# First half of weight chunk 0 issued from ScalarE's queue, a wait split in two, u made by ScalarE, the result stored in three pieces

## The chip, the cores and the metric

The kernel runs on the 8 cores of one Trainium2 chip, as one program on all of them. Each core computes 128 of the 1024 tokens and reads all the weights itself, about 75 MB; nothing is exchanged between cores. The metric is the time of the slowest core, in microseconds (us). The four cores 0 to 3 lie on one die, 4 to 7 on the other.

## What is computed

```python
u = rmsnorm(x, norm_g)
b_a, c_a, x_a, z_a, val, gate, z_b, q, z_x, g_a, g_b, g_x = split(u @ w_in)      # 12 blocks of 1024 columns
y_a = (silu(z_a) * b_a * causal_dwconv3(c_a * x_a)) @ w_out_a
y_b = (silu(z_b) * silu(layernorm(causal_dwconv31(val * sigmoid(gate)) + bias))) @ w_out_b
k, v = split(rmsnorm(mem, mem_norm_g) @ w_kv)                                    # 256 memory rows
y_x = (silu(z_x) * softmax(q k^T / 16) v) @ w_out_x                              # 4 heads of 256
h = x + (sigmoid(g_a) * y_a + sigmoid(g_b) * y_b + sigmoid(g_x) * y_x) @ w_o
out = rmsnorm(h, final_g)
```

## The kernel before

**Tiling.** The weights come as 72 chunks of 1 MB (128 partitions x 2048 float32), in the order of `CHUNK_ORDER`: eight chunks alternate gate and val (chunk 0 is the first of gate, chunk 7 the last of val), then g_a (8, 9), k (10, 11), g_a (12, 13), k (14, 15), v and q in turns (16 to 23), then c_a, x_a, z_a and the rest, and the chunks of w_o last. The products keep float32 precision from reduced-precision matmuls: a chunk is split into a high part `w_hi` (ScalarE, L569, a copy that rounds) and a low part `raw_low` (VectorE, L812, the chunk minus its high part), and TensorE multiplies the high part by the high and low parts of u (L1164 for gate and val, L1128 and L1129 elsewhere), then the low part by the high part of u (L1170 or L1134). The chunks of c_a and x_a are not split: they are multiplied by u itself (L1181).

**Four queues of work.** SyncE (SP) issues all loads in the order written. ScalarE (ACT) and VectorE (DVE) work through lists written out by hand; `round_to(c)` on ScalarE and `split_to(c)` on VectorE make all the parts up to chunk c, and semaphores tie the engines together (`hi_done`, `lo_done`, `chunk_done`). Raw chunks lie in 8 slots, high parts in 4.

**The opening.** SP issues the loads of x with the gains, of the 30 rows that precede the core's tokens (`halo_rows`, for the convolution), of chunk 0 in two halves, and of chunks 1 to 5, then the memory, chunk 6, the parameters and chunk 7. The rows are normalised and transposed on TensorE, ScalarE makes the high part of u (L603) and VectorE the low part (L851). Chunk 0 alone is split in halves: VectorE makes the high part of its first half (L858) and both low parts (L862, and L829 for the second), ScalarE the high part of the second half (L609). TensorE starts the low products of chunk 0 when both low parts are there.

**Gate and val.** `pair_chunk` multiplies chunks 0 to 7. After each, ScalarE copies one half of the result (L636, L644) and VectorE adds the other (L894, L901), which gives `glu` (L904). Ahead of the gate of pair 2, ScalarE's list has the high parts of chunks 6 and 7; behind it come two blocks of mem_hi (L627) and VectorE's mem_lo (L882). When the last `glu` is there, VectorE joins `u` from its two parts in one instruction (L907), and ScalarE begins the convolution over 31 taps.

**The convolution.** ScalarE starts it with 8 products with bias (L549), and multiplies 19 more taps, 8 products each (L555); VectorE adds the products of a tap with one instruction (L785) and does 11 taps itself (L801, ordered behind L549). `PER_CHUNK` says how many products ScalarE (first number) and VectorE (second) do behind each chunk; for chunk 10 the first 8 of ScalarE's count are the L549. `tile_ready(kind, n, ahead)` lets ScalarE run `ahead` chunks past the end of a tile before it turns to that tile's result, here the sigmoid of g_a (L652).

**The end.** Columns 0 to 383 of the result are scaled and stored by ScalarE (L762, L764), columns 384 to 1023 scaled by VectorE (L1109) and stored by SP (L514). The last residual sum on VectorE is the third instruction of L1087.

Of the kernel before, what the change touches and what calls it, by code (L numbers as in the profile page):

```python
# [16 lines left out]
D = 1024  # L17
S = 1024
MEM = 256
KB = D // P  # L20
# [99 lines left out]
CONV_FROM = CHUNK_AT["k", 0, 0]  # L120
PER_CHUNK = {"g_a": (4, 2), "k": (9, 6), "v": (8, 4), "q": (3, 1), "c_a": (8, 5), "x_a": (8, 5), "z_a": (3, 1)}
PER_CHUNK_LATER = (4, 2)
# [15 lines left out]
WARM_UP = 19  # L138
ACT_COLS = 384

F32 = mybir.dt.float32
# [11 lines left out]
def build(nc, x_own, x_halo, mem, mem_channels, weights, params, final_g, out):  # L153
# [3 lines left out]
    with ctx:  # L157
# [195 lines left out]
        def sem(name):  # L353
            return ctx.enter_context(nc.semaphore(name))


        raw_loaded = [sem(f"raw_loaded{s}") for s in range(RAW_SLOTS + len(LATE_SLOTS))]
        first_half_hi = sem("first_half_hi")
        hi_done = sem("hi_done")
        lo_done = sem("lo_done")  # L360
# [19 lines left out]
        u_lo_done = sem("u_lo_done")  # L380
        u_joined = sem("u_joined")

# [98 lines left out]
        def _(sp):  # L481
# [14 lines left out]

            sp.dma_start(raw[:, 0, first_half], weights[0][:, first_half]).then_inc(first_half_loaded, 16)
            sp.dma_start(raw[:, 0, second_half], weights[0][:, second_half]).then_inc(raw_loaded[0], 16)
# [13 lines left out]
            sp.dma_start(final_gain[:], final_g.to_broadcast([P, D])).then_inc(final_loaded, 16)  # L512
            sp.wait_ge(out_ready[1], 1)
            sp.dma_start(out[:, ACT_COLS:D], out_rows[:, ACT_COLS:D]).then_inc(out_stored, 16)  # L514
            sp.wait_ge(out_stored, 16)

# [17 lines left out]
        @block.scalar  # L534
        def _(act):
            rounded = [0]
            multiplied = [0]
# [68 lines left out]
            for f in range(KB // 2):  # L606
                u_round(f)
            act.wait_ge(raw_loaded[0], 16)
            act.activation(w_hi[:, 0, second_half], raw[:, 0, second_half], ACT.Copy).then_inc(hi_done, 1)  # L609
            rounded[0] = 1  # L610
            round_to(1)

            def mem_norm():
# [36 lines left out]
            for n in range(2):  # L650
                tile_ready("g_a", n)
                act.activation(merged[:, half(n)], one_bank("g_a", n), ACT.Sigmoid).then_inc(g_a_done, 1)  # L652
                tile_ready("k", n)
                act.activation(in_two(k_hi, n), two_banks("k", n), ACT.Copy).then_inc(k_hi_done, 1)
                if n == 1:
                    mem_norm()
# [111 lines left out]
        def _(dve):  # L768
# [90 lines left out]
            for f in range(1, KB // 2):  # L859
                u_rest(f)  # L860
            dve.wait_ge(first_half_hi, 1)
            dve.tensor_tensor(w_lo(0)[:, first_half], raw[:, 0, first_half], w_hi[:, 0, first_half].bitcast(F32),  # L862
                              ALU.subtract)
            low_part(w_lo(0)[:, second_half], raw[:, 0, second_half], w_hi[:, 0, second_half], hi_done, 1, lo_done)
# [22 lines left out]
            for j in range(PAIRS):  # L887
# [8 lines left out]
                if j >= 2:  # L896
# [8 lines left out]
            split_to(CHUNK_AT["g_a", 0, 0] + 1)  # L905
            dve.wait_ge(u_lo_done, KB)
            dve.tensor_tensor(u[:], u_hi[:, :, HALO - HALO_A:WIN].bitcast(F32), u_lo[:, :, HALO - HALO_A:WIN].bitcast(F32),  # L907
                              ALU.add).then_inc(u_joined, 1)

# [180 lines left out]
            def gained(i):  # L1090
# [17 lines left out]
            dve.wait_ge(out_gained, 3)  # L1108
            dve.tensor_scalar(out_rows[:, ACT_COLS:D], out_rows[:, ACT_COLS:D], out_rstd, None,  # L1109
                              ALU.mult).then_inc(out_ready[1], 1)  # L1110

        @block.tensor
        def _(pe):
# [36 lines left out]
            def pair_chunk(kind, j, before=None):  # L1150

                c = CHUNK_AT[(kind, *HALVES[j])]
                slot = SPLIT_AT[c] % SPLIT_SLOTS
                if before:
                    pe.wait_ge(first_half_hi, 1)
                else:
                    pe.wait_ge(hi_done, SPLIT_AT[c] + 1)
                for at in range(KB):
                    if before:
                        before(at)  # L1160
                    for b in range(PAIR):
                        cols = slice((at * PAIR + b) * P, (at * PAIR + b + 1) * P)
                        into = main[:, pair_banks(kind, j).start + b, 0:2 * WIN]
                        pe.matmul(into, w_hi[:, slot, cols], u_parts[:, at, :], start=at == 0, stop=False)  # L1164
                pe.wait_ge(lo_done, SPLIT_AT[c] + 1)
                for at in range(KB):
                    for b in range(PAIR):
                        cols = slice((at * PAIR + b) * P, (at * PAIR + b + 1) * P)
                        into = main[:, pair_banks(kind, j).start + b, 0:WIN]
                        last = pe.matmul(into, w_lo(c)[:, cols], u_hi[:, at, :], start=False, stop=at == KB - 1)  # L1170
                last.then_inc(chunk_done, 1)
# [95 lines left out]

            for j in range(PAIRS):
                if j >= 2:
                    pe.wait_ge(val_summed, j - 1)  # L1270
# [32 lines left out]
            for j in range(PAIRS):  # L1303
                if j == 0:
                    pe.wait_ge(u_joined, 1)
                    pe.wait_ge(mem_row_done, 1)
# [177 lines left out]
```

## Time and profile before

| | |
|---|---|
| median of 3 runs | 278.54 us (278.46 to 278.74) |
| the profiled execution | 276.62 us; span 274.8 us on its slowest core, 3 |
| spans of cores 0 to 7 | 274.6, 274.7, 274.6, 274.8, 274.7, 274.6, 274.3, 274.7 us |
| mean granted TensorE clock, share of 2.4 GHz | 0.996, 0.988, 0.992, 0.995, 0.996, 0.993, 0.994, 0.988 |
| busy on core 3 | TensorE 96%, VectorE 89%, ScalarE 81%, GpSimd 5% |
| moved on core 3 | 79.71 MB, 290 GB/s over the span |

The span runs from the first to the last instruction of a core; the execution's own time is 1.8 us longer. Three engines and the transfers are all busy above four fifths, so the busy shares alone do not say which of them sets the end. The views that do are the waits (who stood idle for whom), the timeline of one engine (is there a hole in it, and what ended the hole), and the same event read on several cores.

### The profile page before, as it was taken

What the parts mean: (1) busy time and instruction counts of PE and PEld (TensorE: products, weight loads), DVE (VectorE), ACT (ScalarE), POOL (GpSimd) and SP (SyncE); (2) the same over time, 40 slices, a digit from 0 to 9 for tenths busy, and PEclk for the clock granted to TensorE, in tenths of its full rate; (3) what the DMA queues carried; (4) which work ended last, traced back from release to release, by engine and by line L of the source; (5) the groups of instructions that cost most, each with busy time, mean ns of one, the idle gap of its engine ahead of it and who ended that gap; (6) DMA issues with size and microseconds to landing.
All of it is one profiled execution on the core that took longest, in us unless ns stands there. A gap on an engine that the chain in (4) does not pass through costs nothing.

```text
span 274.8 us, 4127 instructions; the slowest of 8 cores (274.3 to 274.8 us)
## 1 busy us (share of the span) xinstructions
PE 263.6 (96%) x1558; PEld 230.6 (84%) x1558; DVE 245.8 (89%) x291; ACT 222.5 (81%) x343; POOL 12.5 (5%) x10
## 2 busy tenths in 40 slices
PE   8889999999999999999999999999999999999991
PEld 8689999898987887899999888888787888887881
DVE  2776769999999999999999999999898987999974
ACT  4759669699999999799979787679979978775362
POOL 1000000000000000000000000000000052054000
PEclk9999999999999999999999999999999999999997
DMA  6999999999997776889999999978999999999101
GB/s 148 357 321 354 327 354 331 346 345 347 339 337 254 258 269 198 285 290 303 267 317 317 316 318 309 322 269 231 327 327 357 330 337 346 348 336 332 54 0 76
DMA packets 11728, 79.71 MB, mean 290 GB/s; under 512 B 1311, under 2 KB 1567, under 8 KB 2493
## 3 DMA queue, kind: packets, MB, share of 16 engines
q1 hardware_dynamic: 11565, 79.26, 86.7%
q8 instruction: 12, 0.20, 0.3%
q10 hardware_dynamic: 144, 0.20, 0.2%
q14 instruction: 7, 0.06, 0.1%
HBM read 78.93 MB, written 0.52 MB: 289 GB/s over the span
## 4 chain that ended last, share of the span: by engine, by line
DVE 42%; issue 18%; ACT 15%; PE 10%; DMA 10%; SPq 3%; DVEq 0%; ACTq 0%
DVE raw_low L812 17%; DMA raw<-weights 10%; DVE conv_b L785 8%; ACT w_hi L569 6%; DVE conv_b L801 5%; PE main L1134 2%; PE main L1128 2%; PE main L1129 2%; ACT tap_products L555 2%; SPq L492 2%; DVE conv_a L937 1%; ACT conv_b L711 1%; ACT conv_b L549 1%; DVE v_lo L923 1%; DVE raw_low_after_taps L812 1%
## 5 line engine op out<-in xcount | busy, mean ns | idle before, releaser
L812 DVE TENSOR_TENSOR raw_low<-raw,w_hi 128x2048 fp32r<-128x2048 f32 x57 | 130.7, 2313 | 5.8 <-ACT w_hi L569 5.8
L569 ACT ACTIVATE w_hi<-raw 128x2048 fp32r<-128x2048 f32 x57 | 107.8, 1909 | 13.9 <-PE main L1134 8.3
L1128 PE MATMUL main<-w_hi,u_parts 128*128 128x512 f32 x128 | 51.2, 400 | 0.0
L1129 PE MATMUL main<-w_hi,u_parts 128*128 128x512 f32 x128 | 50.3, 393 | 0.0
L555 ACT ACTIVATE tap_products<-glu,param 128x128 f32<-128x128 f32 x152 | 47.1, 391 | 3.7 <-DVE conv_b L785 3.6
L1134 PE MATMUL main<-raw_low,u_parts 128*128 128x512 f32 x120 | 32.9, 396 | 0.5 <-DVE raw_low L812 0.4
L1181 PEld LDWEIGHTS main<-u,raw 128*128 128x128 f32 x256 | 29.2, 191 | 0.4
L1181 PE MATMUL main<-u,raw 128*128 128x130 f32 x256 | 29.3, 275 | 0.0
L1128 PEld LDWEIGHTS main<-w_hi,u_parts 128*128 128x128 f32 x128 | 24.1, 188 | 5.1
L1129 PEld LDWEIGHTS main<-w_hi,u_parts 128*128 128x128 f32 x128 | 24.1, 188 | 5.0
L1134 PEld LDWEIGHTS main<-raw_low,u_parts 128*128 128x128 f32 x120 | 22.4, 188 | 6.4 <-DVE raw_low L812 1.4
L801 DVE SCALAR_TENSOR_TENSOR conv_b<-glu,param,conv_b 128x128 f32<-128x128 f32 x88 | 25.3, 346 | 1.9
L785 DVE TENSOR_TENSOR conv_b<-conv_b,tap_products 128x1024 f32<-128x1024 f32 x19 | 23.2, 1219 | 0.9
L1164 PE MATMUL main<-u_parts,w_hi 128*128 128x316 f32 x128 | 20.5, 311 | 1.3 <-DVE w_hi L858 1.1
L1164 PEld LDWEIGHTS main<-u_parts,w_hi 128*128 128x128 f32 x128 | 18.6, 188 | 1.7 <-DVE w_hi L858 1.2
L1170 PE MATMUL main<-u_parts,raw_low 128*128 128x158 f32 x128 | 15.4, 273 | 1.1 <-DVE raw_low L829 1.1
L1170 PEld LDWEIGHTS main<-u_parts,raw_low 128*128 128x128 f32 x128 | 15.1, 191 | 1.4 <-DVE raw_low L829 1.4
L526 POOL TENSOR_TENSOR y_b_lo<-conv_b,y_b_hi 128x512 fp32r<-128x512 f32 x2 | 5.2, 2625 | 221.6 <-ACT y_b_hi L735 221.6
L1195 PE MATMUL main<-mem_hi,w_hi 128*128 128x256 f32 x64 | 15.1, 279 | 0.0
L1196 PE MATMUL main<-mem_lo,w_hi 128*128 128x256 f32 x64 | 15.1, 279 | 0.0
L1128 PE MATMUL main<-w_hi,mem_hi 128*128 128x512 f32 x32 | 12.8, 401 | 0.6 <-ACT merged L652 0.6
L1129 PE MATMUL main<-w_hi,mem_lo 128*128 128x512 f32 x32 | 12.6, 395 | 0.0
(212 smaller groups left out, 397.0 us busy)
## 6 DMA issues: line engine op xcount, KB each, us to landing
raw<-weights SPq DMA_DIRECT2D x65, 1024.0 KB, 13.4
raw_after_a<-weights SPq DMA_DIRECT2D x3, 1024.0 KB, 15.4
raw_after_taps<-weights SPq DMA_DIRECT2D x3, 1024.0 KB, 16.3
raw<-weights SPq DMA_DIRECT2D x2, 512.0 KB, 8.4
mem_columns<-mem_channels SPq DMA_DIRECT2D x1, 1024.0 KB, 23.2
mem_rows<-mem SPq DMA_DIRECT2D x2, 512.0 KB, 20.0
x_gains<-x_own SPq DMA_DIRECT2D x1, 520.0 KB, 4.3
final_gain<-final_g SPq DMA_DIRECT2D x1, 512.0 KB, 17.4
```

What stands on the lines that cost most here:

```text
L555: act.activation(tap_products[:, tap % 2, c, :], window, ACT.Copy, scale=weight).then_inc(tap_multiplied, 1)
L569: act.activation(w_hi[:, m % SPLIT_SLOTS, :], raw_chunk(n), ACT.Copy).then_inc(hi_done, 1)
L785: dve.tensor_tensor(conv_b[:], conv_b[:], tap_products[:, tap % 2, :, :], ALU.add).then_inc(tap_added, 1)
L801: dve.scalar_tensor_tensor(out=conv_b[:, c, :], in0=glu[:, c, tap:tap + TOK], scalar=param[:, at:at + 1], in1=conv_b[:, c, :], op0=ALU.mul ...
L812: dve.tensor_tensor(w_lo(n), raw_chunk(n), w_hi[:, m % SPLIT_SLOTS, :].bitcast(F32), ALU.subtract).then_inc(lo_done, 1)
L1128: pe.matmul(into, rows_hi[:, at, rows], hi, start=at == 0, stop=False)
L1129: pe.matmul(into, rows_lo[:, at, rows], hi, start=False, stop=False)
L1134: last = pe.matmul(into, rows_hi[:, at, rows], lo, start=False, stop=at == KB - 1)
L1164: pe.matmul(into, w_hi[:, slot, cols], u_parts[:, at, :], start=at == 0, stop=False)
L1170: last = pe.matmul(into, w_lo(c)[:, cols], u_hi[:, at, :], start=False, stop=at == KB - 1)
L1181: last = pe.matmul(into[:, b, :], raw_chunk(c)[:, cols], u[:, at, :], start=at == 0 and b == 0, stop=at == KB - 1 and b == PAIR - 1)
L1195: pe.matmul(into, hi, mem_hi[:, at, :], start=at == 0 and b % 2 == 0, stop=False)
```

## The change

Five things change.

1. The load of the first half of chunk 0 leaves SP's list and becomes the first instruction of ScalarE's, ahead of its first table load.
2. TensorE's low products of chunk 0 wait in two steps: the first 8 for a new semaphore `first_half_lo`, which VectorE raises after L862, the other 8 for `lo_done`.
3. `u` is made by ScalarE, straight from the transposed rows in the matmul banks, in 8 activations of 128x130 (`u_itself`), four ahead of the high part of chunk 1 and four behind it. VectorE's L907 goes. TensorE waits for all 8 before the gate of pair 1, which overwrites those banks.
4. ScalarE does 8 products instead of 9 behind each of the four chunks of k and 9 instead of 8 behind each of v; and it turns to the second tile of g_a after 2 chunks past its end, not 3.
5. VectorE scales columns 384 to 1023 in two instructions of 320 columns, and SP stores each by itself.

```diff
-PER_CHUNK = {"g_a": (4, 2), "k": (9, 6), "v": (8, 4), ...
+PER_CHUNK = {"g_a": (4, 2), "k": (8, 6), "v": (9, 4), ...
+RIGHT_COLS = (slice(ACT_COLS, ACT_COLS + 320), slice(ACT_COLS + 320, D))
...
             sp.dma_start(halo_rows[0:HALO, :], x_halo).then_inc(halo_loaded, 16)
-            sp.dma_start(raw[:, 0, first_half], weights[0][:, first_half]).then_inc(first_half_loaded, 16)
             sp.dma_start(raw[:, 0, second_half], weights[0][:, second_half]).then_inc(raw_loaded[0], 16)
...
-            sp.wait_ge(out_ready[1], 1)
-            sp.dma_start(out[:, ACT_COLS:D], out_rows[:, ACT_COLS:D]).then_inc(out_stored, 16)
-            sp.wait_ge(out_stored, 16)
+            for i, cols in enumerate(RIGHT_COLS):
+                sp.wait_ge(out_ready[1], i + 1)
+                sp.dma_start(out[:, cols], out_rows[:, cols]).then_inc(out_stored, 16)
+            sp.wait_ge(out_stored, 2 * 16)
...
         def _(act):
+            act.dma_start(raw[:, 0, first_half], weights[0][:, first_half]).then_inc(first_half_loaded, 16)
...
+            def u_itself(f):
+                act.wait_ge(u_lo_done, 2 * f + 2)
+                for i in range(2):
+                    at = 2 * f + i
+                    act.activation(u[:, at, :], u_turned(f)[:, i * WIN + HALO - HALO_A:(i + 1) * WIN], ACT.Copy,
+                                   scale=gains[:, at:at + 1]).then_inc(u_done, 1)
...
             rounded[0] = 1
+            u_itself(0)
+            u_itself(1)
             round_to(1)
+            u_itself(2)
+            u_itself(3)
...
-                tile_ready("g_a", n)
+                tile_ready("g_a", n, 3 - n)
...
             dve.tensor_tensor(w_lo(0)[:, first_half], raw[:, 0, first_half], w_hi[:, 0, first_half].bitcast(F32),
-                              ALU.subtract)
+                              ALU.subtract).then_inc(first_half_lo, 1)
...
-            dve.wait_ge(u_lo_done, KB)
-            dve.tensor_tensor(u[:], u_hi[:, :, HALO - HALO_A:WIN].bitcast(F32), u_lo[:, :, HALO - HALO_A:WIN].bitcast(F32),
-                              ALU.add).then_inc(u_joined, 1)
...
-            dve.tensor_scalar(out_rows[:, ACT_COLS:D], out_rows[:, ACT_COLS:D], out_rstd, None,
-                              ALU.mult).then_inc(out_ready[1], 1)
+            for cols in RIGHT_COLS:
+                dve.tensor_scalar(out_rows[:, cols], out_rows[:, cols], out_rstd, None, ALU.mult).then_inc(out_ready[1], 1)
...
-                pe.wait_ge(lo_done, SPLIT_AT[c] + 1)
+                pe.wait_ge(first_half_lo if before else lo_done, SPLIT_AT[c] + 1)
                 for at in range(KB):
+                    if before and at == KB // 2:
+                        pe.wait_ge(lo_done, SPLIT_AT[c] + 1)
...
             for j in range(PAIRS):
+                if j == 1:
+                    pe.wait_ge(u_done, KB)
```

VectorE around the end of gate and val (`glu` is the last one, the `raw_low` behind it belong to chunks 10 and 11, `conv_b<-glu` are its own taps), before:

```order
L901 TENSOR_TENSOR val<-main,val 128x316
L904 TENSOR_TENSOR glu<-val,gate 128x316
L907 TENSOR_TENSOR u<-u_parts 128x1040
L812 TENSOR_TENSOR raw_low<-raw,w_hi 128x2048
L801 SCALAR_TENSOR_TENSOR conv_b<-glu,param,conv_b 128x128 x6
L812 TENSOR_TENSOR raw_low<-raw,w_hi 128x2048
L785 TENSOR_TENSOR conv_b<-conv_b,tap_products 128x1024
```

and with the change:

```order
L915 TENSOR_TENSOR val<-main,val 128x316
L918 TENSOR_TENSOR glu<-val,gate 128x316
L826 TENSOR_TENSOR raw_low<-raw,w_hi 128x2048
L815 SCALAR_TENSOR_TENSOR conv_b<-glu,param,conv_b 128x128 x6
L826 TENSOR_TENSOR raw_low<-raw,w_hi 128x2048
L799 TENSOR_TENSOR conv_b<-conv_b,tap_products 128x1024
```

Only the joining of u went; the six taps and the first add of products stand where they stood.

ScalarE from the last `w_hi` of gate and val's stretch (chunk 10) to the sigmoid of g_a's second tile (the second `merged<-main`), before:

```order
L569 ACTIVATE w_hi<-raw 128x2048
L549 ACTIVATE conv_b<-glu,param 128x128 x8
L555 ACTIVATE tap_products<-glu,param 128x128
L569 ACTIVATE w_hi<-raw 128x2048
L555 ACTIVATE tap_products<-glu,param 128x128 x9
...
L654 ACTIVATE k_hi<-main 128x1024
L569 ACTIVATE w_hi<-raw 128x2048
L555 ACTIVATE tap_products<-glu,param 128x128 x9
L569 ACTIVATE w_hi<-raw 128x2048
L555 ACTIVATE tap_products<-glu,param 128x128 x8
L652 ACTIVATE merged<-main 128x512
```

and with the change:

```order
L572 ACTIVATE w_hi<-raw 128x2048
L552 ACTIVATE conv_b<-glu,param 128x128 x8
L572 ACTIVATE w_hi<-raw 128x2048
L558 ACTIVATE tap_products<-glu,param 128x128 x8
...
L668 ACTIVATE k_hi<-main 128x1024
L572 ACTIVATE w_hi<-raw 128x2048
L558 ACTIVATE tap_products<-glu,param 128x128 x8
L666 ACTIVATE merged<-main 128x512
L572 ACTIVATE w_hi<-raw 128x2048
L558 ACTIVATE tap_products<-glu,param 128x128 x9
```

The high part of chunk 11 comes one product earlier, and the sigmoid stands one chunk and its products earlier.

## Rows read from the trace of the kernel before

**Rows 1.** The page's first part: TensorE's busy time and weight loads, core 3.

```profile
PE 263.6 (96%) x1558; PEld 230.6 (84%) x1558; DVE 245.8 (89%) x291; ACT 222.5 (81%) x343; POOL 12.5 (5%) x10
```

**Rows 2.** TensorE's waits, core 3: us in total, times, longest.

```profile
PE main L1134 <- DVE raw_low L812: 0.6, 2, 0.4
PE main L1128 <- ACT merged L652: 0.6, 1, 0.6
PE main L1134 <- DVE raw_low_after_a L812: 0.5, 1, 0.5
```

**Rows 3.** Timeline, opening, core 3: start us, us, instructions, [idle before <-releaser].

```profile
5.37 1.21 DVE L836 CUSTOM_DVE_ANT_0 halo_squares<-halo_rows 30x1024 f32<-30x1024 f32 x1 [4.33 <-DMA halo_rows<-x_halo]
...
10.68 2.90 PE L1164 MATMUL main<-u_parts,w_hi 128*128 128x316 f32 x16 [1.09 <-DVE w_hi L858]
...
12.28 1.21 DVE L862 TENSOR_TENSOR raw_low<-raw,w_hi 128x1024 fp32r<-128x1024 f32 x1
...
13.44 1.91 ACT L569 ACTIVATE w_hi<-raw 128x2048 fp32r<-128x2048 f32 x1 [1.41 <-DMA raw<-weights]
14.68 2.02 PE L1170 MATMUL main<-u_parts,raw_low 128*128 128x158 f32 x16 [1.10 <-DVE raw_low L829]
```

**Rows 4.** Timeline of TensorE, core 7: its first products.

```profile
12.02 4.07 PE L1164 MATMUL main<-u_parts,w_hi 128*128 128x316 f32 x16 [1.18 <-DVE w_hi L858]
```

**Rows 5.** Timelines of ScalarE, chunk 7's high part: cores 3, 6 and 7.

```profile
36.49 1.92 ACT L569 ACTIVATE w_hi<-raw 128x2048 fp32r<-128x2048 f32 x1 [2.23 <-DMA raw<-weights]
...
35.88 1.92 ACT L569 ACTIVATE w_hi<-raw 128x2048 fp32r<-128x2048 f32 x1 [1.66 <-DMA raw<-weights]
...
36.25 1.92 ACT L569 ACTIVATE w_hi<-raw 128x2048 fp32r<-128x2048 f32 x1 [1.68 <-DMA raw<-weights]
```

**Rows 6.** Timelines of VectorE, last residual sum: cores 3, 6 and 7.

```profile
269.30 0.42 DVE L1087 TENSOR_TENSOR x_gains<-main,x_gains 128x256 f32<-128x256 f32 x1 [0.17 <-PE main L1229]
...
268.72 0.42 DVE L1087 TENSOR_TENSOR x_gains<-main,x_gains 128x256 f32<-128x256 f32 x1 [0.17 <-PE main L1229]
...
269.44 0.42 DVE L1087 TENSOR_TENSOR x_gains<-main,x_gains 128x256 f32<-128x256 f32 x1 [0.17 <-PE main L1229]
```

**Rows 7.** Timeline of VectorE, core 3: chunk 7's low part, first add, next wait.

```profile
41.15 2.28 DVE L812 TENSOR_TENSOR raw_low<-raw,w_hi 128x2048 fp32r<-128x2048 f32 x1
...
51.58 1.23 DVE L907 TENSOR_TENSOR u<-u_parts 128x1040 f32<-128x1040 f32 x1
52.73 2.28 DVE L812 TENSOR_TENSOR raw_low<-raw,w_hi 128x2048 fp32r<-128x2048 f32 x1
...
57.02 2.29 DVE L812 TENSOR_TENSOR raw_low<-raw,w_hi 128x2048 fp32r<-128x2048 f32 x1 [0.43 <-ACT w_hi L569]
59.23 1.22 DVE L785 TENSOR_TENSOR conv_b<-conv_b,tap_products 128x1024 f32<-128x1024 f32 x1
...
199.08 2.29 DVE L812 TENSOR_TENSOR raw_low_after_taps<-raw_after_taps,w_hi 128x2048 fp32r<-128x2048 f32 x1 [1.15 <-ACT w_hi L569]
```

**Rows 8.** Timeline of ScalarE, core 3: start of the convolution, chunk 11's high part.

```profile
51.69 3.20 ACT L549 ACTIVATE conv_b<-glu,param 128x128 f32<-128x128 f32 x8 [2.43 <-DVE glu L904]
...
55.09 1.90 ACT L569 ACTIVATE w_hi<-raw 128x2048 fp32r<-128x2048 f32 x1
56.90 2.73 ACT L555 ACTIVATE tap_products<-glu,param 128x128 f32<-128x128 f32 x9
```

**Rows 9.** Stretches, core 3: busy PE, PEld, DVE, ACT, POOL, clock, DMA share, GB/s.

```profile
4.00:8.00 4.00, 4.00 (x30) 4.00 (x29) 2.29 (x6) 2.40 (x6) 0.00 (x0) 1.00 0.93 158
8.00:36.00 28.00, 25.63 (x195) 24.54 (x194) 20.92 (x23) 18.89 (x24) 0.00 (x0) 1.00 1.00 344
```

**Rows 10.** Issue of the left store (timeline), then both stores' DMA view (KB, us to landing).

```profile
271.51 0.37 ACTq L764 DMA_DIRECT2D out<-out_rows  x1
...
out<-out_rows SPq DMA_DIRECT2D x1, 320.0 KB, 2.5
out<-out_rows ACTq DMA_DIRECT2D x1, 192.0 KB, 2.9
```

More of the change, by code:

```diff
@@ L120 @@
 CONV_FROM = CHUNK_AT["k", 0, 0]
-PER_CHUNK = {"g_a": (4, 2), "k": (9, 6), "v": (8, 4), "q": (3, 1), "c_a": (8, 5), "x_a": (8, 5), "z_a": (3, 1)}
+PER_CHUNK = {"g_a": (4, 2), "k": (8, 6), "v": (9, 4), "q": (3, 1), "c_a": (8, 5), "x_a": (8, 5), "z_a": (3, 1)}
 PER_CHUNK_LATER = (4, 2)
@@ L358, in build @@
         first_half_hi = sem("first_half_hi")
+        first_half_lo = sem("first_half_lo")
         hi_done = sem("hi_done")
@@ L380, in build @@
         u_lo_done = sem("u_lo_done")
-        u_joined = sem("u_joined")
+        u_done = sem("u_done")
         mem_squared = sem("mem_squared")
@@ L1304, in _ @@
                 if j == 0:
-                    pe.wait_ge(u_joined, 1)
+                    pe.wait_ge(u_done, KB)
                     pe.wait_ge(mem_row_done, 1)
```

## The prediction

> **What bounds the kernel now.** The page comes first, and it misleads: TensorE is busy for 263.6 of 274.8 us [rows 1], so every microsecond won on it would seem to count. The view of its waits speaks against that. On core 3, past the opening, it stands idle for 0.6, 0.6 and 0.5 us, each time for a part that VectorE or ScalarE delivers late [rows 2]. An engine with such holes is fed by others; where it starts does not decide where it ends.
>
> The same event on several cores settles it. Core 7 begins its first products at 12.02 us, core 3 at 10.68 [rows 3, 4], 1.3 us apart, and the spans differ by 0.1 us the other way. What does predict the end is the moment at which ScalarE can round chunk 7, for which it waits on the transfer: 36.49 us on core 3, 35.88 on core 6, 36.25 on core 7 [rows 5]. From there to the last residual sum [rows 6] it is 269.30 - 36.49 = 232.8 us on core 3, 268.72 - 35.88 = 232.8 on core 6, and 233.2 on core 7. The five other cores give 232.8 as well. So on seven of eight cores the end is the landing of chunk 7 plus a constant. The timeline shows why: behind chunk 7's high part ScalarE makes the copies of gate and the blocks of mem_hi, VectorE adds and makes mem_lo, and from its low part of chunk 7 at 41.15 us [rows 7] VectorE runs to its wait of 1.15 us ahead of 199.08 without a hole but one, 0.43 us at 57.02, where it waits for the high part of chunk 11 [rows 7]. TensorE, with its three waits, hangs on this chain.
>
> **The change, part by part,** against the profiled execution (276.62 us, span 274.8).
>
> *The split wait.* The high products of chunk 0 end at 10.68 + 2.90 = 13.58 us, the low part of the first half at 12.28 + 1.21 = 13.49, and TensorE starts the low products at 14.68 [rows 3]. It can do 8 of 16 in 2.02 / 2 = 1.0 us from 13.6 on, and the other 8 from 14.68: chunk 0 ends 1.0 us earlier. On the path this is worth 0. TensorE arrives earlier at parts that VectorE delivers no sooner, and its three waits grow by what it won. The cover is the chain through chunk 7; were it gone, the gain would be 1.0 us.
>
> *u on ScalarE.* Eight activations of 128x130. The nearest rows are the products of 128x128: 2.73 / 9 = 0.30 us in a row, and 3.20 / 8 = 0.40 with a bias [rows 8]. Four of them, 1.2 to 1.6 us, lie in the 1.41 us in which ScalarE waits for chunk 1 [rows 3], so chunk 1 is rounded at most 0.2 us late. The other four end at about 15.35 + 1.2 = 16.6, near the end of chunk 0's products, so the copy of gate (L636) queued behind them is not held. Nor is TensorE: its new wait is before chunk 2. Cost 0; at worst 0.2 us on work that has over 2 us of slack before chunk 7.
>
> *u off VectorE.* This takes 1.23 us [rows 7] out of the very engine whose chain sets the end, and is the term to be careful with. Without it the low part of chunk 10 ends at 53.9 us rather than 55.0. Next in VectorE's list are six taps that wait for the 8 products with bias on ScalarE. These start at 51.69, when `glu` is there, and end at 54.89 [rows 8]. `glu` stands ahead of the removed instruction and moves not at all. So the taps start at 54.9 as before, and 1.0 us of the gain turns into a new hole. Worth 0.0, at most 0.1.
>
> *One product fewer ahead of chunk 11.* ScalarE rounds chunk 11 at 54.8 instead of 55.09, so VectorE's hole of 0.43 shrinks by 0.3 and the low part ends at 59.0. But then VectorE's add needs eight products, and one fewer is done by now: 56.60 + 7 x 0.30 + 0.39 = 59.1 us. It starts at 59.1 and not at 59.23 [rows 7, 8]. This is the first gain on the chain: 0.13 us, between 0.1 and 0.3. From there VectorE has no hole up to 199 us, so it reaches the end.
>
> *The sigmoid of g_a earlier.* The wait of 0.6 us [rows 2] goes. What is late next is the low part of chunk 16 from VectorE. Worth 0 beyond the 0.13.
>
> *The load from ScalarE's queue.* The bytes ahead of chunk 7 are the same, on the same engines; only their order changes. Between 4 and 8 us these engines are 93% busy [rows 9], so 0.3 us is idle, and about 0.2 us more before 4 us. A second list ready from the start can fill at most 0.5 us, and chunk 7 lands by that much earlier; or it fills nothing. Near the lower end, since the holes are also start-up: 0.2 us.
>
> *Three stores.* Now the left store is issued at 271.51 and lands 2.9 us later; the right one is issued ahead of it and takes 2.5, so it lands at least 0.4 us earlier [rows 10]. The left one ends the kernel. The second right store comes one issue (0.37 us, as the left one's) after the first, which itself starts some 0.2 us sooner: it lands at about the old time of the left one. Worth 0, between -0.1 and +0.3.
>
> Sum: 0.13 + 0.2 = 0.33 us less: 276.3 us for a profiled execution, and with the same distance to the median, 278.54 - 0.33 = 278.2.
>
> **The rivals.**
>
> *A shorter slow opening (277.5).* The transfers move 158 GB/s from 4 to 8 us and 344 GB/s after [rows 9], with the engines busy both times: 4 x (1 - 158/344) = 2.2 us is lost there. If the slowness belongs to the first pieces of the weights, it now begins some 1.5 us earlier, under the load of x, and ends earlier. Half of the loss won back is 1.1 us; chunk 7 and the end follow it: 278.54 - 0.13 - 1.0 = 277.4 to 277.5. For it speaks that full rate begins just when chunk 0 is through; against it, that the engines are shared, so what x loses it takes from the same budget.
>
> *TensorE does set the end (276.7).* Then the 1.0 us of chunk 0 and the 0.6 us wait add up, and part of the others: 278.54 - 1.8. Against it stand cores 3 and 7.
>
> *The opening becomes too late (279.4).* The first half now competes with the halo rows, and VectorE's first long instruction waits for these (5.37 us [rows 3]), with all of u queued behind it: the reciprocals, x_normed, the transposes and both parts. 512 KB at 158 GB/s is 3.3 us. If the halo lands that much later, the first product starts at 14.0. Of this 1.0 us is won back by the split wait, and TensorE's later waits, 0.6 + 0.6 + 0.5 = 1.7 us [rows 2], absorb more; 0.6 us is left. If in addition the clock falls while TensorE has nothing to do (core 7's 16 products take 4.07 us and core 3's 2.90, its mean clock is 0.988 against 0.995), it is 1.2 us more: +0.6 to +1.8, say 0.9. It decides once the first product starts later than 10.68 + 1.0 + 1.7 = 13.4 us. Against it: core 7 bears 1.3 us unharmed.
>
> The Trainium skill bears on this ("DMA: Bandwidth & Descriptors", Queues, rings and completion order): each of the 16 engines takes turns between SP's and ScalarE's rings a packet of several descriptors at a time. By that, x would still go first and the halo behind the half chunk, which is this rival's late halo. The same page (Rules for kernel authors) says that spreading loads over queues saves only issue time; by that the 0.2 us of the sum would be 0, and the time 278.4. No row here has two rings active at the start.
>
> *The change does nothing (278.5).* All terms are within 0.1 us of zero and chunk 7 lands when it did.
>
> **How the numbers follow.** The forecast as summed 0.42, a shorter slow opening 0.20, TensorE 0.05, too late 0.20, nothing 0.13. The forecast by itself is 277.9 to 278.6. Leaving out TensorE's case and the far ends of the two at the sides, 8 in 10 lie in 277.4 to 279.2. The measurement can tell 0.2%, 0.56 us: below 278.0 is faster, above 279.1 slower. Faster: 0.20 x 0.9 + 0.05 + a tenth of the forecast's case, 0.27. Slower: most of the late case, 0.18. Same: 0.55.
>
> **What would show it.** In the changed profile: VectorE idle for about 1 us ahead of its taps at 55 us, for ScalarE; the wait at chunk 11 near 0.1; TensorE's low products of chunk 0 in two groups; its wait for L652 gone and those for low parts larger; and 232.7 us from the rounding of chunk 7 to the last residual sum on most cores. If this distance stays and the rounding comes 1 us earlier, the first rival is right. If the distance is longer and TensorE has no waits after 20 us, the late opening is. If the distance shrinks by over 0.5 us, the chain is not what I take it for, and the prediction fails there.

## The result: 280.3 us, slower, and the profile after

| | before | changed |
|---|---|---|
| median | 278.50 us (278.18 to 278.74, 4 runs) | 280.32 us (280.21 to 280.44, 4 runs) |
| ratio, with 95% interval | | 1.0056 (1.0039 to 1.0074) |
| profiled execution, span of its slowest core | 276.62 us, 274.8 us | 280.36 us, 278.3 us |
| mean of the eight spans | 274.6 us | 276.6 us |
| first product of chunk 0, cores 0 to 7 | 10.2 to 12.0 us | 14.3 to 16.5 us |

The predicted 278.2 us and its whole range, 277.4 to 279.2, are missed by over 1 us. The profiled execution of the kernel before was 1.9 us below its own median, which is why the two profiled executions lie 3.7 us apart (their spans 3.5) and the medians 1.8. The mean span grew by 2.0 us. (The quotient of the two medians is 1.0065, inside the interval.)

The page of the changed kernel, core 7: the busy line that answers to [rows 1], and the first line of the chain that ended last. In the kernel before this chain was 42% VectorE and 10% TensorE.

```profile
PE 265.5 (95%) x1558; PEld 234.0 (84%) x1558; DVE 244.9 (88%) x291; ACT 224.9 (81%) x351; POOL 12.5 (4%) x10
...
PE 76%; DVE 10%; ACT 5%; issue 4%; DMA 3%; SPq 0%; DVEq 0%; ACTq 0%
```

TensorE's waits on core 7 (us in total, times, longest), the answer to [rows 2]:

```profile
PE main L1257 <- DVE x_normed L855: 5.3, 1, 5.3
PE main L1251 <- DVE ones L846: 1.1, 1, 1.1
PE turn L1222 <- DVE merged L1076: 0.4, 1, 0.4
PE main L1175 <- DVE w_hi L872: 0.3, 1, 0.3
PE main L1145 <- DVE raw_low L826: 0.2, 1, 0.2
```

In the kernel before, core 3 had one more wait past the opening than [rows 2] shows:

```profile
PE turn L1209 <- DVE merged L1065: 0.4, 1, 0.4
```

So 2.1 us of waits past the opening have shrunk to 0.6 (the 0.4 and the 0.2 of the lines above), and a new one of 5.3 us stands in the opening. The timeline of core 7 there, against [rows 3, 4], shows whose it is:

```profile
0.74 0.38 SPq L496 DMA_DIRECT2D x_gains<-x_own  x1
0.75 0.41 ACTq L538 DMA_DIRECT2D raw<-weights  x1
1.17 0.49 SPq L497 DMA_DIRECT2D halo_rows<-x_halo  x1
...
9.30 1.06 ACT L589 ACTIVATE x_squares<-x_gains 128x1024 f32<-128x1024 f32 x1 [6.61 <-DMA x_gains<-x_own]
10.78 1.21 DVE L850 CUSTOM_DVE_ANT_0 halo_squares<-halo_rows 30x1024 f32<-30x1024 f32 x1 [9.75 <-DMA halo_rows<-x_halo]
12.75 1.09 PE L1257 MATMUL main<-ident,x_normed 128*128 128x128 f32 x4 [5.32 <-DVE x_normed L855]
...
16.35 4.58 PE L1175 MATMUL main<-u_parts,w_hi 128*128 128x316 f32 x16 [0.35 <-DVE w_hi L872]
17.90 1.17 ACT L615 ACTIVATE u<-main,x_gains 128x130 f32<-128x130 f32 x4
17.95 1.22 DVE L876 TENSOR_TENSOR raw_low<-raw,w_hi 128x1024 fp32r<-128x1024 f32 x1
18.91 1.96 ACT L572 ACTIVATE w_hi<-raw 128x2048 fp32r<-128x2048 f32 x1
...
20.73 2.53 PE L1183 MATMUL main<-u_parts,raw_low 128*128 128x158 f32 x16
```

Both x and the halo are late (read from where ScalarE's squares and VectorE's halo squares can start): on the eight cores x lands at 8.2 to 9.9 us (before: 4.3 to 6.3) and the halo at 9.0 to 11.2 (4.8 to 6.8). In the mean that is 3.7 us for x and 4.3 us for the halo. The DMA view of core 7 (KB, us from issue to landing) has the three loads that share the start:

```profile
x_gains<-x_own SPq DMA_DIRECT2D x1, 520.0 KB, 8.5
raw<-weights ACTq DMA_DIRECT2D x1, 512.0 KB, 9.3
...
halo_rows<-x_halo SPq DMA_DIRECT2D x1, 120.0 KB, 9.6
```

On core 3 of the kernel before x took 4.3 us and the halo 4.2. The first half of chunk 0, issued 1 us sooner than before, lands at 8.4 to 10.1 us instead of 9.2 to 10.2, so it gains hardly anything. The windows that answer to [rows 9], core 7: the engines' rate in 4 to 8 us is again low with the DMA engines fully busy, and this time x lies in that stretch.

```profile
4.00:8.00 4.00, 3.42 (x27) 3.23 (x25) 0.00 (x0) 0.00 (x0) 0.00 (x0) 1.00 1.02 176
8.00:36.00 28.00, 22.79 (x146) 21.84 (x147) 18.09 (x25) 20.68 (x34) 0.00 (x0) 0.82 0.99 332
```

Chunk 7 on ScalarE and the last residual sum, core 3 of the changed kernel, the answer to [rows 5, 6]: 271.88 - 37.73 = 234.15 us, where it was 232.81.

```profile
37.73 1.92 ACT L572 ACTIVATE w_hi<-raw 128x2048 fp32r<-128x2048 f32 x1 [0.53 <-DMA raw<-weights]
...
271.88 0.42 DVE L1098 TENSOR_TENSOR x_gains<-main,x_gains 128x256 f32<-128x256 f32 x1 [0.17 <-PE main L1242]
```

What is constant now starts elsewhere. From the end of chunk 0's products to the last residual sum it is 249.4 to 249.5 us on cores 0, 2, 4 and 6 of the changed kernel, 249.7 to 250.1 on the rest (core 7: 273.07 - 23.26 = 249.8), while the kernel before had 251.1 to 252.6. The shortest, 249.4 us, also comes back in the experiments below, and I take it for TensorE's own pace from there; the kernel before then had 1.6 to 3.2 us to spare.

### The profile page after: what moved, and what is told of

The parts are those of the page before. It is cut to its first block, busy times and chain, and to the rows that moved or that the text cites. A ratio compares the mean times of both kernels' runs of the same rounds, so it can differ in the third digit from the quotient of the medians.

```text
span 278.3 us, 4137 instructions; the slowest of 8 cores (275.3 to 278.3 us)
## 1 busy us (share of the span) xinstructions
PE 265.5 (95%) x1558; PEld 234.0 (84%) x1558; DVE 244.9 (88%) x291; ACT 224.9 (81%) x351; POOL 12.5 (4%) x10
## 4 chain that ended last, share of the span: by engine, by line
PE 76%; DVE 10%; ACT 5%; issue 4%; DMA 3%; SPq 0%; DVEq 0%; ACTq 0%
PE main L1145 13%; PE main L1139 13%; PE main L1140 13%; PE main L1194 10%; PE main L1175 8%; PE main L1183 5%; DVE raw_low L826 4%; DMA halo_rows<-x_halo 3%; PE main L1209 3%; PE main L1215 3%; PE main L1208 3%; ACT w_hi L572 2%; PE turn L1222 1%; ACT conv_b L725 1%; DVE raw_low_after_taps L826 1%
## 5 line engine op out<-in xcount | busy, mean ns | idle before, releaser
L1175 PE MATMUL main<-u_parts,w_hi 128*128 128x316 f32 x128 | 22.2, 330 | 0.5 <-DVE w_hi L872 0.3
L1175 PEld LDWEIGHTS main<-u_parts,w_hi 128*128 128x128 f32 x128 | 20.5, 206 | 0.7 <-DVE w_hi L872 0.5
L1183 PEld LDWEIGHTS main<-u_parts,raw_low 128*128 128x128 f32 x128 | 15.9, 199 | 0.0
L1208 PE MATMUL main<-mem_hi,w_hi 128*128 128x256 f32 x64 | 15.1, 280 | 0.0
L1209 PE MATMUL main<-mem_lo,w_hi 128*128 128x256 f32 x64 | 15.1, 279 | 0.0
L1139 PE MATMUL main<-w_hi,mem_hi 128*128 128x512 f32 x32 | 12.7, 398 | 0.0
L1140 PE MATMUL main<-w_hi,mem_lo 128*128 128x512 f32 x32 | 12.7, 396 | 0.0
## 6 DMA issues: line engine op xcount, KB each, us to landing
raw_after_a<-weights SPq DMA_DIRECT2D x3, 1024.0 KB, 16.5
raw<-weights SPq DMA_DIRECT2D x1, 512.0 KB, 10.1
```

Of the source, the lines that this page charges most:

```text
L1139: pe.matmul(into, rows_hi[:, at, rows], hi, start=at == 0, stop=False)
L1140: pe.matmul(into, rows_lo[:, at, rows], hi, start=False, stop=False)
L1208: pe.matmul(into, hi, mem_hi[:, at, :], start=at == 0 and b % 2 == 0, stop=False)
L1209: pe.matmul(into, hi, mem_lo[:, at, :], start=False, stop=False)
```

## The experiments

Each was timed against the kernel before on its own chip (277.5 to 278.0 us there), so the ratios are what compares. "Distance" is from the start of chunk 7's high part to the last residual sum.

**1. Undo the load alone.** The changed kernel with

```diff
-            act.dma_start(raw[:, 0, first_half], weights[0][:, first_half]).then_inc(first_half_loaded, 16)
...
             sp.dma_start(halo_rows[0:HALO, :], x_halo).then_inc(halo_loaded, 16)
+            sp.dma_start(raw[:, 0, first_half], weights[0][:, first_half]).then_inc(first_half_loaded, 16)
```

> The changed kernel with one part undone: the load of the first half of chunk 0 is back in SP's list, third, behind x_gains and halo_rows. Theory 1 (the second ring puts half a chunk beside x and the halo rows, in the stretch where the transfers are slow, and the late opening makes TensorE the bound): x_gains is on the chip at about 5 us again, the first product starts at 10 to 12 us, and the time falls from 280.3 to 278.4 us, with the chunk 7 rounding to the last residual sum at 232.7 us. Rival, theory 2 (what costs is the other edits, u on ScalarE and the shifted products): the time stays near 280.3 us.

277.8 us, ratio 0.9997 (0.9975 to 1.0019). First product at 10.3 to 12.7 us, x at 4.5 to 7.0. The loss is gone with this one line. (The expected 278.4 us belongs to the other chip's median of 278.5; the ratio agrees with it.) The distance is 232.4 on six cores and 232.6 on two. Core 1:

```profile
38.30 1.92 ACT L572 ACTIVATE w_hi<-raw 128x2048 fp32r<-128x2048 f32 x1 [2.33 <-DMA raw<-weights]
...
270.64 0.42 DVE L1098 TENSOR_TENSOR x_gains<-main,x_gains 128x256 f32<-128x256 f32 x1 [0.17 <-PE main L1242]
```

**2. The load alone.** The kernel before with the two lines of the diff that move it, and nothing else.

> The kernel before with this one part of the change alone: the first half of chunk 0 issued as ScalarE's first instruction. Theory 1: the opening is as late as in the changed kernel, first product at 14 to 16 us, and the time is 280.3 to 281.3 us (up to 1.0 us more than with the whole change, since TensorE is the bound and lacks the split wait). Theory 2: 278.5 us.

280.15 us, ratio 1.0087 (1.0065 to 1.0108): the whole loss. x lands at 7.3 to 9.8 us, the first product starts at 13.8 to 16.5.

**3. The same order on one queue.** The kernel before, with the half chunk ahead of x in SyncE's list:

```diff
+            sp.dma_start(raw[:, 0, first_half], weights[0][:, first_half]).then_inc(first_half_loaded, 16)
             sp.dma_start(x_gains[:], x_own).then_inc(own_loaded, 16)
```

> The kernel before, all loads on SP's one ring, but the first half of chunk 0 ahead of x_gains and halo_rows. It separates the order of the bytes from the second ring. If the bytes matter (theory 1 in its wide form): x_gains lands 1.5 to 4 us later than in the kernel before and the time is between 278.8 and 280.5 us. If the second ring by itself does the harm: below 278.8 us, since there is only one.

280.28 us, ratio 1.0082 (1.0056 to 1.0108). So no second queue is needed for a loss of this size; 512 KB ahead of x on SyncE's own queue do it too. Two of its cores, 0 and 2, start early enough (13.4 and 13.2 us) and keep the distance of 232.81; the six that start at 15.1 to 16.5 have 234.1 to 234.8. In this run the limit lies between 13.4 and 15.1 us.

**4. The load from ScalarE's queue, but behind x.** The changed kernel, its load moved behind ScalarE's wait for x:

```diff
-            act.dma_start(raw[:, 0, first_half], weights[0][:, first_half]).then_inc(first_half_loaded, 16)
...
             act.wait_ge(own_loaded, 16)
+            act.dma_start(raw[:, 0, first_half], weights[0][:, first_half]).then_inc(first_half_loaded, 16)
```

> The changed kernel with the load still on ScalarE's ring, but issued only when x_gains has landed. Two rings are active, only not while x is under way. Theory 1: x_gains lands at about 5 us, the time is 278.4 us, up to 278.9 if the half chunk now comes late. If a second ring slows the transfers whenever it is used: above 279.5 us.

282.61 us, ratio 1.0166 (1.0141 to 1.0192), and the 278.4 to 278.9 us expected by theory 1 are missed by 4 us. x is early again, 4.5 to 6.2 us, but the half chunk lands at 15.5 to 17.6. On core 0 it is issued at 6.17 us, when SyncE has issued the second half, chunks 1 to 5 and mem_columns. TensorE's first products on core 0 wait for it through VectorE (the view ends at 22 us and holds 14 of the 16):

```profile
17.47 0.69 DVE L872 CAST w_hi<-raw 128x1024 fp32r<-128x1024 f32 x1 [5.90 <-DMA raw<-weights]
18.22 4.06 PE L1175 MATMUL main<-u_parts,w_hi 128*128 128x316 f32 x14 [7.17 <-DVE w_hi L872]
```

The other queue did not bring it ahead of them. By its number alone the result falls in the expectation's other branch, a second queue that slows the transfers whenever it is used, and the run does not rule a share of that out: in 8 to 18 us core 0 moved 301 GB/s, against 359 in the kernel before (and 296 in experiment 3, which has one queue). How much of the late landing is the loads in front and how much the lower rate was not separated. What it does show is that a first product at 16.3 to 18.3 us costs, though x is early.

**5 and 6. The date of the first product, with the loads as they were.** The kernel before with all loads as they were, but two (then four) useless squares of x ahead of the real one:

```diff
+            for i in range(2):
+                act.activation(x_squares[:], x_res, ACT.Square, accum_out=sumsq[:, 0:1]).then_inc(again, 1)
+                act.wait_ge(again, i + 1)
```

> The kernel before with two useless squares of x ahead of the real one on ScalarE (1.07 us each and a wait), all loads as before: the first product comes 2.2 to 2.6 us later, at 12.4 to 14.5 us, and nothing else changes. Theory (TensorE had 1.9 us to spare on the tightest core and 3.1 us on core 3): +0 to +0.6 us, 278.2 to 279.0. Rival, that a late opening is paid from the first microsecond: +2.3 us, 280.6. Rival, that the cost of the changed kernel is in the memory system and not in the date of the first product: 278.2.

277.89 us, ratio 1.0011 (0.9998 to 1.0023), first product at 12.2 to 14.1 us. 2 us of delay are nearly free. The four cores that start at 12.2 to 12.8 us keep the distance of 232.8; on the four that start at 13.6 to 14.1 it is already 233.0 to 234.3. With the 13.4 us of experiment 3 this puts the limit near 13.5 us, for chunk 7 at 36 to 37 us.

> The same with four useless squares: the first product 4.4 to 5 us later, at 14.6 to 17 us, as in the changed kernel (14.3 to 16.5), with all loads as before. Theory: TensorE's path decides on every core; end of chunk 0 + 249.5 gives +2.3 to +3.0 us on the latest core, 280.5 to 281.3, no waits of TensorE after 22 us, and 234.1 us or more from chunk 7's rounding to the last residual sum. If the date of the first product isn't the cause: 278.2 to 278.8.

280.35 us, ratio 1.0097 (1.0080 to 1.0115), first product at 14.8 to 16.6 us; the distance is 234.1 to 234.9 on all cores. The timeline of its core 3 has the pattern of the changed kernel with x landed at 5.9 us:

```profile
5.91 1.06 ACT L588 ACTIVATE x_squares<-x_gains 128x1024 f32<-128x1024 f32 x1 [3.67 <-DMA x_gains<-x_own]
...
12.97 1.09 PE L1248 MATMUL main<-ident,x_normed 128*128 128x128 f32 x4 [5.44 <-DVE x_normed L845]
...
16.57 4.58 PE L1168 MATMUL main<-u_parts,w_hi 128*128 128x316 f32 x16 [0.34 <-DVE w_hi L862]
20.95 2.53 PE L1174 MATMUL main<-u_parts,raw_low 128*128 128x158 f32 x16
```

So a late opening alone is enough for the whole loss, with no load moved. What it holds besides the date is the lower clock that comes with it: 0.79 to 0.86 in 12 to 36 us on its eight cores, much as in the changed kernel.

**7 and 8. Is chunk 7's landing what bounds the kernel before?** The megabyte of mem_columns is loaded behind chunk 7, in the kernel before and in the changed one with its load back on SyncE's queue:

```diff
-            sp.dma_start(mem_columns[:], mem_channels).then_inc(mem_channels_loaded, 16)
             load(MEMORY_AT)
             sp.dma_start(param[:], params).then_inc(param_loaded, 16)
-            for c in range(MEMORY_AT + 1, MEMORY_ROWS_AT):
+            load(MEMORY_AT + 1)
+            sp.dma_start(mem_columns[:], mem_channels).then_inc(mem_channels_loaded, 16)
+            for c in range(MEMORY_AT + 2, MEMORY_ROWS_AT):
```

> The kernel before, with one change: the 1 MB of mem_columns is loaded behind chunk 7 instead of ahead of chunk 6, so chunk 7 should land about 3 us earlier (1 MB at the 344 GB/s of rows 9). Theory (the opening sets TensorE's own path, which ends 249.4 to 249.8 us after the end of chunk 0's products in every core of the changed kernel that had no waits; the landing of chunk 7 sets the other path, 232.8 us long; the later of the two decides): on core 7 of the kernel before TensorE's path would end at 18.05 + 249.5 = 267.6 us where the last residual sum stood at 269.44, so removing the landing gives 1.5 to 2 us: 276.5 to 277.2 us, TensorE without waits between 22 and 252 us. Rival, that 232.8 us is a chain of its own that starts elsewhere (chunk 8 or later, or ScalarE's work as such): no more than 0.3 us, 278.0 to 278.5.

276.45 us, ratio 0.9958 (0.9944 to 0.9972): 1.2 us faster than the kernel before. Core 3, with its blocks of mem_hi and its rounding of chunk 8 between:

```profile
33.13 1.92 ACT L570 ACTIVATE w_hi<-raw 128x2048 fp32r<-128x2048 f32 x1 [0.92 <-DMA raw<-weights]
...
38.15 1.71 ACT L628 ACTIVATE mem_hi<-mem_columns,x_gains 128x256 fp32r<-128x256 f32 x4 [2.78 <-DMA mem_columns<-mem_channels]
40.44 1.92 ACT L570 ACTIVATE w_hi<-raw 128x2048 fp32r<-128x2048 f32 x1 [0.58 <-DMA raw<-weights]
...
268.80 0.42 DVE L1088 TENSOR_TENSOR x_gains<-main,x_gains 128x256 f32<-128x256 f32 x1 [0.17 <-PE main L1230]
```

Chunk 7 comes 3.4 us earlier than in [rows 5], the end 0.5 us earlier than in [rows 6]; the distance is now 235.7 us there and 234.2 to 234.8 elsewhere, so chunk 7 no longer leads. The expectation that TensorE would then have no wait between 22 and 252 us was wrong: it idles 0.2 to 1.3 us there, and only core 6 (249.6 us behind chunk 0) stands near TensorE's own pace. The others are up to 2.5 us behind it. The traces say what is next in line: chunk 8, which waited for its transfer on no core of the kernel before, now waits 0.6 to 1.9 us for it on every core, behind mem_columns, and from its rounding to the last residual sum it is 228.3 to 228.4 us on cores 0 to 3 and 228.5 to 228.9 on the rest. No run moved chunk 8 to test this.

> The changed kernel with chunk 0's first half back on SyncE's queue, and mem_columns behind chunk 7 as in the run before this. If TensorE's path then decides, the rest of the change (u on ScalarE, split wait, stores in three pieces) moves it only by what the split wait saves: 0 to 1 us below the run before this, 276 to 277 us. If the split wait saves nothing even where TensorE is the bound, as the traces of the changed kernel hint (249.8 against 249.5 us behind chunk 0), the two are equal within 0.3 us.

276.16 us, ratio 0.9953 (0.9939 to 0.9967): 0.3 us below the run before it, which the intervals do not tell apart. The path behind chunk 8 is 227.9 us on six of eight cores, 0.4 less than there, as the path behind chunk 7 was in experiment 1.

**9. Chunk 7 late, x early.** The kernel before, SyncE waiting for x and the halo before it issues any weights:

```diff
+            sp.wait_ge(own_loaded, 16)
+            sp.wait_ge(halo_loaded, 16)
             sp.dma_start(raw[:, 0, first_half], weights[0][:, first_half]).then_inc(first_half_loaded, 16)
```

> The kernel before, with SyncE waiting for x_own's and x_halo's landings before it issues any weights (about 6 us instead of 1.7). In both kernels 4 KB pieces take 0.4 to 0.9 us each between about 4 and 7.5 us and 0.16 to 0.2 later. If this slow stretch belongs to the first transfers of weights as such (their first microseconds, wherever they lie), it moves to about 7 to 10 us; if it belongs to the time since the start, the first weights now run at the full rate from their start at 7 to 8 us. Either way x is through first, by 6 us. Time by the theory of two paths: the whole train of loads shifts by 1 to 3 us, chunk 7 lands 1 to 3 us later, and the end follows one for one: 279 to 281 us. If the landing of chunk 7 isn't what bounds the kernel before: 278.0 to 278.5.

280.45 us, ratio 1.0102 (1.0077 to 1.0128). Chunk 7's rounding moves to between 36.1 and 40.7 us and the distance is 232.8 on all eight cores. Core 1:

```profile
40.65 1.92 ACT L571 ACTIVATE w_hi<-raw 128x2048 fp32r<-128x2048 f32 x1 [2.26 <-DMA raw<-weights]
...
273.45 0.42 DVE L1089 TENSOR_TENSOR x_gains<-main,x_gains 128x256 f32<-128x256 f32 x1 [0.17 <-PE main L1231]
```

So the path through chunk 7 is real and one for one, as the prediction took it. The windows, with columns as in [rows 9], first of core 3 and behind the gap of core 1, tell where the slow stretch of the transfers went:

```profile
6.00:8.00 2.00, 1.91 (x17) 1.52 (x15) 1.22 (x6) 1.48 (x4) 0.00 (x0) 1.00 0.76 223
8.00:10.00 2.00, 1.05 (x10) 0.74 (x8) 1.09 (x3) 2.00 (x8) 0.00 (x0) 1.00 1.05 389
...
6.00:8.00 2.00, 1.45 (x13) 1.26 (x12) 1.76 (x5) 1.50 (x4) 0.00 (x0) 1.00 0.00 0
8.00:10.00 2.00, 1.74 (x15) 1.32 (x15) 0.46 (x3) 1.89 (x5) 0.00 (x0) 1.00 0.73 158
10.00:12.00 2.00, 0.27 (x4) 0.15 (x3) 0.67 (x2) 1.65 (x6) 0.00 (x0) 0.96 0.94 254
```

Core 1 issues its weights at 6.26 us and moves 158 and 254 GB/s between 8 and 12 us, where core 7 of the kernel before moved 391. On core 1 the stretch has moved with the weights, and cores 2, 4 and 6 are like it. On core 3, which issues them 1.2 us earlier, it is short, and so it is on cores 0, 5 and 7. Why it is one or the other was not tried.

**10. The tap that moved.** The changed kernel with the load on SyncE's queue and the old counts of products, 9 and 8.

> The changed kernel with the load back on SyncE's queue (277.8 us, and 232.37 us from chunk 7's rounding to the last residual sum on six cores, against 232.81 before) and with the old numbers of products at the chunks of k and v (9 and 8 instead of 8 and 9). It tells what part of the 0.43 us was which: if the tap that moved by one chunk gave 0.13 us of it, as predicted, this run shows 232.50; if the whole 0.43 comes from it, 232.81; if all of it comes from the sum for u that left VectorE and the earlier sigmoid, 232.37.

278.11 us, timed once; the distance is 232.72 to 232.77 on all cores, against 232.37 with the new counts. The counts bring 0.38 us of the 0.43, the sum taken off VectorE and the earlier sigmoid at most 0.09. VectorE of experiment 1, core 1, where chunk 7 is rounded at 38.30:

```profile
56.73 1.67 DVE L815 SCALAR_TENSOR_TENSOR conv_b<-glu,param,conv_b 128x128 f32<-128x128 f32 x6 [0.94 <-ACT conv_b L552]
58.53 2.30 DVE L826 TENSOR_TENSOR raw_low<-raw,w_hi 128x2048 fp32r<-128x2048 f32 x1
60.87 1.22 DVE L799 TENSOR_TENSOR conv_b<-conv_b,tap_products 128x1024 f32<-128x1024 f32 x1
```

and of this one, core 3, where it is rounded at 38.18:

```profile
56.61 1.67 DVE L815 SCALAR_TENSOR_TENSOR conv_b<-glu,param,conv_b 128x128 f32<-128x128 f32 x6 [0.94 <-ACT conv_b L552]
58.70 2.29 DVE L826 TENSOR_TENSOR raw_low<-raw,w_hi 128x2048 fp32r<-128x2048 f32 x1 [0.43 <-ACT w_hi L572]
60.91 1.22 DVE L799 TENSOR_TENSOR conv_b<-conv_b,tap_products 128x1024 f32<-128x1024 f32 x1
```

The hole of 0.94 us ahead of the taps is in both, the wait of 0.43 us at chunk 11 only with the old counts. Measured from chunk 7 the add starts 22.57 us later in the one, 22.73 in the other: 0.16 us.

**11 to 13. The clock's share.** The changed kernel with 32 warm-up products, not 19 (`WARM_UP = 32`).

> The changed kernel with 32 instead of 19 warm-up products ahead of x's transposes (0.225 us each at the full clock, so they end near 10.5 instead of 7.5 us and TensorE's idle stretch ahead of the transposes falls from about 5.3 to about 2.3 us on core 7). In the changed kernel the granted clock was 0.79 to 0.86 in 12 to 36 us and 0.93 to 1.00 in the kernel before. Theory with the clock as a part of the loss: the granted clock of 12 to 36 us returns to about 0.93 to 1, chunk 0's products end about 1 to 2 us earlier, and 0.8 to 1.6 us of the 1.8 come back: 278.7 to 279.5 us in place of 280.3. If only the date of the first product matters and not the clock: 280.1 to 280.5 us.

279.67 us, ratio 1.0072 (1.0051 to 1.0093) on its chip, between the two forecasts and no better than the changed kernel's ratio on another. So both were run side by side:

> The changed kernel unaltered, beside the next run on the same chip, since the run with the longer warm-up had other runs of the kernel before beside it than the first measurement of the changed kernel had. Both theories: the ratio to the kernel before again 1.005 to 1.009.

> The changed kernel with 32 warm-up products, beside the unaltered one. In the first run of it the granted clock of 12 to 36 us was back at 0.93 to 1.00, but chunk 0's 32 products still took 5.1 to 7.0 us. If the clock has a part in the loss: 0.4 to 1.0 us less than the changed kernel. If it has none, since those products wait for their roundings at either clock: equal within 0.2 us.

280.03 us, ratio 1.0077 (1.0060 to 1.0094), and 279.88 us, ratio 1.0076 (1.0056 to 1.0095): equal, as the last expectation has it for a clock without a part. The single cores say more. TensorE in the window of 12 to 36 us (us busy, granted clock, DMA share, GB/s), core 7 of the kernel before:

```profile
12.00:36.00 24.00, 23.87 (x170) 0.93 0.99 336
```

core 7 of the changed kernel:

```profile
12.00:36.00 24.00, 22.79 (x146) 0.79 0.99 329
```

and cores 2 and 4 with the longer warm-up, last run:

```profile
12.00:36.00 24.00, 21.91 (x156) 0.93 1.01 341
12.00:36.00 24.00, 22.00 (x150) 0.86 0.99 340
```

Behind its wait of 5.3 us TensorE works at the lower of its two levels (1.2 GHz) for about 10 of these 24 us (a mean of 0.79 between 0.5 and 1). With the longer warm-up six cores have 0.93 or more in the last run, and cores 4 and 6 have 0.86. Cores 2 and 4 start their first products at 15.98 and 15.89 us, and their spans are 276.5 and 277.6; cores 1 and 6 start at 15.83 and 15.70, with 276.5 and 277.5. So the clock seems worth about 1 us of a core's span, read from two pairs of cores that may differ in more than the clock. The mean of the eight spans fell by 0.6 us over the runs of each (276.8 to 276.2), but the two cores at 0.86 are the slowest and set the time of the chip. What a clock kept up on all cores would win back stays open.

## Why the prediction was wrong, point by point

*What bounds the kernel now* held: the distance from chunk 7 is real (experiment 9). What it left out is that TensorE's own path was only 1.6 to 3.2 us shorter. The waits of [rows 2] were taken for the whole of that slack; there was a fourth of 0.4 us, and on core 3 all four together are 2.1 us where 3.2 were to spare. "Core 7 bears 1.3 us unharmed" was read as evidence against the late opening; it showed that slack existed, not that it would bear 4 us.

*The load from ScalarE's queue* is the step that failed. The sum has "The bytes ahead of chunk 7 are the same" and a gain of 0.2 us. That is true for chunk 7 and beside the point: the term priced the load only by what it does to chunk 7, and x and the halo pay for it, 3.7 and 4.3 us in the mean. Where the sum has 0.2 us less, the load alone costs 2.1 us more (experiment 2).

*The opening becomes too late* was the outcome, at 2 chances in 10, and mis-sized: 0.9 us, where the median lost 1.8, the upper end of its +0.6 to +1.8. Its limit, a first product at 13.4 us, came out near the measured 13.5, in part by luck: it was added up from 1.0 us for a split wait that won little in the changed kernel and 1.7 us of waits that understate the slack. Nor is the limit a fixed date. With the longer warm-up core 1 starts at 15.83 us and keeps 232.40, since chunk 7 is rounded only at 38.89 there. The rival's date for the first product was wrong. It took the halo to be late by 3.3 us behind an x that keeps its place, and the first product to start at 14.0 us. Four cores were past 16.

*The split wait* won little in the changed kernel, against "Of this 1.0 us is won back". On core 7 the high products take 4.58 us instead of 2.90, the half's low part is there long before TensorE asks, and all 16 low products run as one group of 2.53 us. Where the high products are quick the term is right: on core 7 of experiment 1 they end at 13.49 us, the low ones start at 13.66, and chunk 0 takes 5.1 us in all, against 6.0 in the kernel before.

The Trainium skill ("DMA: Bandwidth & Descriptors", Queues, rings and completion order) says that each of the 16 engines takes turns between the rings that have work, a packet at a time. The prediction drew from it that x would still go first and the halo come behind the half chunk. Here x and the half chunk, issued at 0.74 and 0.75 us from two queues, landed at 9.3 and 10.0 us on core 7, nearly side by side, and the halo at 10.8. So the late halo came, the early x did not. The same page (Rules for kernel authors) says that spreading loads over queues saves only issue time, which the prediction turned into 278.4 us. The time was 280.3; what the move changed was the order of the loads, and experiment 3 shows a like loss with the half chunk ahead of x on one queue.

*u off VectorE*: right. A hole of 0.94 us ahead of the taps was measured where 1.0 was predicted (experiment 1), and next to nothing is left of the gain. *One product fewer ahead of chunk 11*: right in its place (0.16 us measured, 0.13 predicted) but the term is mis-sized: over the whole path it is 0.38 us. All four chunks of k were changed and only the first was priced; that the other three make up the rest is likely and was not tried. *The sigmoid of g_a*: within 0.09 us together with u. *u on ScalarE*: its two groups of four took 1.17 and 1.20 us on core 7, and TensorE did not wait for them. *Three stores*: from the last residual sum to the end it is 5.1 to 5.2 us in the changed kernel, 5.2 to 5.4 in experiment 2 with the old stores, 5.3 to 5.8 in the kernel before, and 5.1 to 5.7 in experiment 1 with the new ones; no gain that stands out.

*The change does nothing* is what is left of it without the load: 0.9997 (experiment 1), though the path through chunk 7 is 0.43 us shorter. That is below what these runs can tell. *A shorter slow opening*: it did not come. To start half a chunk 1 us earlier only put x into the slow stretch; in the changed kernel 4 to 8 us still moved 176 GB/s. Weights that start 3.8 to 4.6 us later took the stretch with them, on four cores of eight (experiment 9). *TensorE does set the end* is ruled out for the kernel before by experiments 5 and 9, and became true in the changed one.

## What to carry to other kernels

Price a load that is moved to the front by what it delays, one by one, before asking what it brings forward: all queues share the core's 16 engines, and here 512 KB beside x made x 4 us later and itself hardly earlier. Two paths of nearly equal length are measured by making one late on purpose, and the slack read on one core (1.3 us) is a lower bound of it, no more. The gain was in the other direction: the megabyte of mem_columns, loaded behind chunk 7 and not ahead of it, made the kernel 1.2 us faster, until the next load in line, most likely chunk 8, took over.

## What the runs showed of the hardware

- The transfers have a slow stretch near the start of the weights: 158 GB/s in 4 to 8 us [rows 9], and 158 and 254 GB/s in 8 to 12 us on a core that issued the weights at 6.26 us. It is not simply tied to them: on four cores that issued them at 4.8 to 5.2 us, 201 to 238 GB/s in 6 to 8 us were followed by 383 to 420 in 8 to 10, and in the changed kernel, with half a chunk issued 1 us sooner, it stayed in 4 to 8 us.
- The same loads in the same order differ between executions and cores: chunk 7's rounding began at 35.9 to 36.6 us in the profile before and at 35.4 to 38.3 in experiment 1. The profiled execution of the kernel before, 1.9 us below its median, is likely at the good end of that.
- An idle stretch of 5.3 us ahead of the first products left TensorE at a mean granted clock of 0.79 in the next 24 us, against 0.93 on the same core of the kernel before, whose first products come 4.3 us sooner.
